# Expert loop with the narrow path first and a hinted closing branch, and filler matmuls in the routing

**Profile.** The page is one execution under the profiler, slowest core; times in us unless marked ns, Lnnn a source line. Parts: engine busy times, 40 slices in busy tenths (PEclk is TensorE's granted clock), DMA queues, the critical chain, the costliest instruction groups (busy, mean ns, idle before and its releaser), DMA issues.

```text
span 1636.0 us, 19846 instructions
## 1 busy us (share of the span) xinstructions
PE 1549.9 (95%) x7414; PEld 1288.4 (79%) x7415; DVE 1173.3 (72%) x894; ACT 985.4 (60%) x838; POOL 106.7 (7%) x77
## 2 busy tenths in 40 slices
PE   7988999999787999999997999999999999999994
PEld 7867888887676887888886887888888888888883
DVE  4865554456855888444444788888888888888986
ACT  4474433435564776334333777777777777777775
POOL 2600000000001200000001000101001001001000
PEclk9999999999896999999999999999999999999997
DMA  9823555554323999555656899999999999999992
GB/s 329 289 78 123 200 191 184 194 191 155 104 78 117 334 367 375 183 184 181 203 182 202 287 374 369 373 370 370 385 374 371 375 374 369 383 377 367 377 372 93
DMA packets 222060, 441.93 MB, mean 270 GB/s; under 512 B 10785, under 2 KB 10945, under 8 KB 222000
## 3 DMA queue, kind: packets, MB, share of 16 engines
q1 hardware_dynamic: 214752, 428.44, 73.2%
q0 software_dynamic: 7248, 12.64, 2.6%
HBM read 443.15 MB, written 10.53 MB: 277 GB/s over the span
## 4 chain that ended last, share of the span: by engine, by line
PE 90%; DVE 5%; ACT 2%; issue 1%; DMA 1%; POOL 0%; ACTq 0%; SPq 0%; POOLq 0%; DVEq 0%
PE ps L1159 27%; PE ps L1161 27%; PE ps L1160 27%; PE ps L1500 1%; DVE w_lo L803 1%; PE ps L1341 1%; PE ps L1342 1%; PE ps L1343 1%; PE ps L1259 1%; PE ps L1296 1%; PE ps L1273 1%; DVE sc L922 1%; ACT w_hi L524 1%; DVE sc L906 1%; PE ps L1427 0%
## 5 line engine op out<-in xcount | busy, mean ns | idle before, releaser
L803 DVE TENSOR_TENSOR w_lo<-raw,w_hi 128x2048 fp32r<-128x2048 f32 x406 | 943.8, 2334 | 314.4 <-ACT w_hi L524 314.3
L524 ACT ACTIVATE w_hi<-raw 128x2048 fp32r<-128x2048 f32 x406 | 777.5, 1916 | 313.2 <-PE ps L1161 300.4
L1159 PE MATMUL ps<-w_hi,act_hi 128*128 128x512 f32 x1376 | 544.7, 396 | 22.0 <-issue 9.8
L1161 PE MATMUL ps<-w_hi,act_lo 128*128 128x512 f32 x1376 | 539.1, 392 | 0.0
L1160 PE MATMUL ps<-w_lo,act_hi 128*128 128x512 f32 x1376 | 538.8, 392 | 0.0
L1159 PEld LDWEIGHTS ps<-w_hi,act_hi 128*128 128x128 f32 x1376 | 260.4, 189 | 78.7 <-issue 18.5
L1161 PEld LDWEIGHTS ps<-w_hi,act_lo 128*128 128x128 f32 x1376 | 260.0, 189 | 55.2
L1160 PEld LDWEIGHTS ps<-w_lo,act_hi 128*128 128x128 f32 x1376 | 260.3, 189 | 52.6
L1159 PE MATMUL ps<-w_hi,hT_hi 128*128 128x512 f32 x616 | 242.4, 393 | 0.0
L1161 PE MATMUL ps<-w_hi,hT_lo 128*128 128x512 f32 x616 | 240.2, 390 | 0.0
L1160 PE MATMUL ps<-w_lo,hT_hi 128*128 128x512 f32 x616 | 239.8, 389 | 0.0
(11 more groups left out here) (167 smaller groups left out, 891.3 us busy)
## 6 DMA issues: line engine op xcount, KB each, us to landing
raw<-in_moe_w_gate SPq DMA_DIRECT2D x112, 1024.0 KB, 7.2
raw<-in_moe_w_up SPq DMA_DIRECT2D x112, 1024.0 KB, 7.3
raw<-in_moe_w_down SPq DMA_DIRECT2D x112, 1024.0 KB, 6.9
raw<-in_ffn_w_gate SPq DMA_DIRECT2D x14, 1024.0 KB, 5.0
raw<-in_ffn_w_up SPq DMA_DIRECT2D x14, 1024.0 KB, 5.0
raw<-in_ffn_w_down SPq DMA_DIRECT2D x14, 1024.0 KB, 4.8
raw<-in_na_w_qkv SPq DMA_DIRECT2D x12, 1024.0 KB, 13.9
raw<-in_gqa_w_qkv SPq DMA_DIRECT2D x6, 1024.0 KB, 4.9
```

Source lines behind the costliest of these rows:

```text
L524: act.activation(w_hi[:, n % SPLIT], raw[:, n % RAW], ACT.Copy).then_inc(hi_ready, 1)
L803: dve.tensor_tensor(w_lo[:, n % SPLIT], raw[:, n % RAW], w_hi[:, n % SPLIT].bitcast(F32), ALU.subtract).then_inc(lo_ready, 1)
L1159: pe.matmul(out, hi, wh, start=start, stop=False)
L1161: return pe.matmul(out, lo, wh, start=False, stop=stop)
```

**Old kernel.**

| what | value |
| --- | --- |
| time, median of 3 runs | 1641.39 us (1638.74 to 1643.2) |
| time of the profiled execution | 1637.88 us |
| span in the profile | 1636.0 us |
| TensorE matmul busy | 1549.9 us (95%) |
| VectorE busy | 1173.3 us (72%) |
| ScalarE busy | 985.4 us (60%) |
| granted TensorE clock, mean | 0.975 |

**Reference program.**

```python
def moe_swiglu(h, w_router, w_gate, w_up, w_down):
    ht = h.reshape(B * S, D)                          # 256 x 1024
    logits = (ht @ w_router).astype(jnp.float32)      # 8 experts
    top_vals, top_idx = lax.top_k(logits, TOP_K)      # top 2
    gates = jax.nn.softmax(top_vals, axis=-1)
    gate_full = jnp.sum(jax.nn.one_hot(top_idx, N_EXPERTS) * gates[..., None], axis=1)
    y = jnp.zeros((B * S, D), jnp.float32)
    for e in range(N_EXPERTS):
        y = y + gate_full[:, e:e + 1] * swiglu(ht, w_gate[e], w_up[e], w_down[e])
    return y.reshape(B, S, D)
...
def swiglu(h, w_gate, w_up, w_down):                  # D_FF = 3584
    return (jax.nn.silu(h @ w_gate) * (h @ w_up)) @ w_down
```

**Modification.** In the loop's body the test is turned round: the narrow path stands first and the wide path is the else branch. The loop of these three engines gets the hint that its closing branch goes back. TensorE gets 31 matmuls of 512 columns whose results nobody reads: 12 ahead of the second token tile's turn, 10 after the logits, 4 after the tokens are split, 5 after the gather.

```diff
         def by_width(eng, j, wide_job, narrow_job):
 
             is_wide = eng.value_load(wide[0:1, bass.ds(j, 1)], min_val=0, max_val=1)
-            with eng.If(is_wide > 0):
+            with eng.If(is_wide < 1):
+                narrow_job(j)
+            with eng.Else():
                 wide_job(j)
-            with eng.Else():
-                narrow_job(j)
 
         def all_jobs(eng, wide_job, narrow_job):
 
-            with eng.Fori(0, E) as j:
+            with nc.Fori(0, E, engines=[eng.engine], hint_back_edge=True) as j:
                 by_width(eng, j, wide_job, narrow_job)
...
+            def keep_awake(n, bank, still, moving):
+
+                for _ in range(n):
+                    pe.matmul(ps[:, bank, :], still, moving, start=True, stop=True)
+
+            outputs_hi = act_hi[:, 0, 0:P], act_hi[:, 0:2, :].rearrange("p b n -> p (b n)")
+            tokens_hi = tok_hi[:, 0, 0:P], tok_hi[:, 0, 0:COLS]
             pe.wait_ge(wr_in, 16)
             for t in range(T):
+                if t == 1:
+                    keep_awake(12, 1, *outputs_hi)
                 turn_norm(6, t)
...
             last.then_inc(logits_ready, 1)
+            keep_awake(10, 1, *outputs_hi)
             pe.wait_ge(chosen_ready, 1)
...
             pe.wait_ge(tok_ready, T)
+            keep_awake(4, 2, *tokens_hi)
             pe.wait_ge(pick_ready, T)
             gather_slots((6, 7), x_turned)
+            keep_awake(5, 2, *tokens_hi)
             pe.wait_ge(wide_ready, 1)
             all_jobs(pe, wide_job, narrow_job)
```

**After the run.** Change in run time: -1.2%.

The changed kernel takes 1619.69 us, median of four runs (1618.88 to 1622.81), against 1640.07 us for the kernel before in the same comparison: a ratio of 0.9882 with a 95% interval of 0.9871 to 0.9894, 20.4 us less. The forecast had 1631 us and a range of 1623 to 1640, so the direction was right and about half the gain was missed. The profiled execution took 1619.7 us with a span of 1617.9 us, 18.1 us under the span before.

What follows compares the result with a forecast made beforehand. The prediction took TensorE to set the time, so savings at seams reach the end. From 1641.4 us it took 5 us for routing and 5 us for seams, giving about 1631 us, range 1623 to 1640.

Steps and rivals of the forecast that it cites:

- The bound: Expert loop: TensorE busy 100 of 100 us, waiting between 800 and 1600 us only at seams of 8.66 and 1.14 us.
- the size of the seams: Wide to narrow in the expert loop: 8.66 us gap plus 2.2 us of half-clock products, of which 5 us is saved.
- hole for five fillers: Before the first expert product: the last five fillers take 1.1 us and fit a 2.21 us wait.
- Narrow to wide: Entry of the wide path: now a jump, hidden behind ScalarE's output copy, which already holds that seam for 2.75 us.
- case for a slower kernel: Wide entry 2.75 becomes 8.66 us, half-clock fillers add 2.4 us, exit wins nothing: about 1649 us; slower given 0.07.
- The routing: Before the expert loop: fillers keep the clock up, worth 6.7 us by terms, counted as 5 us.
- 4.34 us hole: TensorE's idle between the two token tiles: twelve fillers at 0.23 us, 2.7 us, fit it; clock fell to 0.79 after.
- the forecast's two halves of 5 us each: Routing with fillers saves 5 us, and the wide-to-narrow seam in the expert loop saves 5 us.

**Why the prediction was wrong about the size.**

**The main cause of the gain is the order of the branches.** With that alone the kernel took 1625.18 us against 1638.76 (ratio 0.9911, interval 0.9894 to 0.9927), 13.6 us less. In its profile, which is 11.9 us shorter, nearly all of it lies where a narrow expert starts: the gap after the wide expert fell from 8.66 to 2.26 us and the full clock stayed behind it, TensorE entered the loop 2.4 us sooner, and the 1.14 us seam behind a narrow expert went. With the hint added there was no gap after the wide expert, only a wait of 0.90 us 24 matmuls later, and the kernel took 1622.85 us. The hint alone left 7.27 us and gave 4.5 us in all (1634.25). The fillers' instructions ahead of the loop do not change this: with and without them, the gap was 7.27 to 8.72 us in the three kernels with the wide path first and 0 to 2.26 us in the five with the narrow path first.

**The bound was right.** The forecast said that TensorE sets the time in the expert loop and that what is saved at a seam reaches the end. From the close of the second narrow expert behind the wide one to that of the last, the trace has 474.21 us before and 474.22 after, and what was won earlier is still there at the end.

**The step that failed was the size of the seams.** The forecast found 8.66 us of gap after the wide expert and 2.2 us of half clock behind it, and counted only 5 us of these 10.9. Between the wide expert's first product and the next narrow one's close the trace lost 10.2 us, nearly all of it. No row supported the half; a gap in which nothing is awaited and whose cause the change takes away should have been counted whole, less the 0.9 us for which the third weight piece then makes TensorE wait.

**A seam was not seen at all.** The forecast read the 2.21 us ahead of the first expert product as VectorE's wait (the profile names `act_lo`), and as a hole for five fillers. But the narrow path needs only the first half of `act_lo` for its first matmuls, and that half was done at 522.26 us, 4.3 us before TensorE started. With the branches turned round the wait vanished while VectorE's work stood at the same times: 26.23 us from the first turn to the first product instead of 28.63. With the hint alone the same idle time carried the label "issue" (2.38 us). So it was the way into the far branch. The 1.14 us behind a narrow expert went as well, with the order or with the hint.

**Narrow to wide.** The forecast let this jump hide behind ScalarE's output copy, 2.75 us. With the loop's change and no fillers it did (2.75); in the changed kernel it was 3.97 us, 1.2 us not hidden. With all the fillers cut to 8 columns it was 3.35 us, with the first twelve cut 3.31, and with the fillers but the old loop 2.75. So it is longer where the fillers' instructions and the turned order come together; why stays open. The forecast's case for a slower kernel had 8.66 us here.

**The routing.** The forecast gave fillers 5 us and assumed that they hold the clock by filling a 4.34 us hole, behind which it had seen the clock low. In the kernel before, the clock fell inside that hole, at about 503 us. In the changed kernel it had fallen before the first filler ran, while TensorE worked on the first tile's logits (2.98 us instead of 1.95), so there was nothing left to hold. The first twelve took 5.17 us instead of the 2.7 assumed, and the second turn came 1.65 us late, as the forecast's case for a slower kernel had it (about 1649 us there; its terms add up to 1649.7).

What the fillers gave was an earlier return: the clock was back at 1.00 from about 507 us instead of 530, in time for the gather. That their worth came near the forecast's size is luck, as it came by another way. In the profiles the fillers are worth 3.5 of the 5.9 us by which the first product came sooner; the other 2.4 are the order's. In the times they are worth 3.2 us on top of the loop's change (1619.69 against 1622.85, whose intervals overlap, 0.9871 to 0.9894 and 0.9884 to 0.9917). By themselves they gave nothing (1639.15, ratio 1.0001, interval 0.9992 to 1.0011): there the clock fell later and stayed low through the gather, and a seam in the loop grew from 1.14 to 3.40 us. With the fillers cut to 8 columns the changed kernel took 1625.87 us (ratio 0.9915, interval 0.9902 to 0.9928), clear of the changed kernel's, so what they give hangs on their width.

So the forecast's two halves of 5 us each were in truth about 16 for the loop (1622.85 against 1638.76) and about 3 for the fillers.

The Trainium skill, "Runtime: NRT & Kernel Launch", section "Instruction fetch mechanics", says that a taken branch whose target lies outside the instructions at hand has to fetch them before it can go on. The trace agrees as far as it reaches: the 8.66 us after the wide expert had nothing awaited, and went to 2.26 us when the narrow body came to lie right behind the test. The packets of the instruction queue fit as well. In the kernel before, two start between 891 and 892 us, inside that gap (888.33 to 896.99 us), and one at 523.8 us, just ahead of the 2.21 us at the loop's entry. The changed kernel has none between 881 and 890 us and none between 519 and 523 us, around the same two places. A whole execution has 45 such packets with the old loop, with and without fillers, 42 with the hint alone, 41 with the order alone and 40 with both. From 1030 to 1590 us, where one narrow expert follows another, neither kernel has any. Not shown is why TensorE started only 3 us after the gap's last packet had landed, and how the hint acts.

**What to carry to other kernels.**

In a loop with a runtime branch, try the path that is taken most, or entered after the longest body, directly behind the test. Count a gap labelled "issue" at such a seam whole, together with the half clock behind it, less what the next wait will then hold. A releaser that the profile names at a seam should be held against the program: if the first instruction there needs something that was done earlier, the idle time belongs to the seam and not to that releaser. Filler matmuls did not keep the clock up here. It came back during twelve that took 5.17 us in one run and just behind ten that took 4.61 us, at half clock, in another; they gained where a long stretch at half clock would have followed, and delayed the work behind them where they ran past their hole.

**What was not expected of the hardware.**

- Two runs of the same routing code, with the same 31 fillers, lost the clock at different places: in the changed kernel over 500 to 505 us (0.50), with the loop as before only after 505 us (1.00, then 0.85, then 0.50 from 510). The gain of fillers is therefore uncertain by several microseconds: with the first twelve cut to 8 columns single runs lay between 1620.35 and 1628.66 us.
- With the fillers ahead of the old loop, a seam inside the loop changed: the one behind the first narrow expert that follows the wide one grew from 1.14 to 3.40 us, and the stretch that holds it from 119.99 to 123.79 us.
- Matmuls of 8 columns cost about half as much as those of 512, with 64 times fewer columns: ten took 2.27 us against 4.61 us, both at half clock, and twelve 1.51 us against 2.99 us, both at full clock.
